# Delta rule stage: where half-turn 1 is prepared, which banks the z tiles use, and where the dilated product's first tile and the readout's roots stand

## The diff under test

There are four edits.

The preparation of half-turn 1 moves: its PE and ACT parts (`values_turn`, `attn_decays`, `attn_exp`, `grow_decays`, `grow_exp`, `keys_turn`, `queries`) stand within the inverse, at steps 8, 13 and 18, its five DVE operations (`values`, `mask_attn`, `keys`, `weigh_attn`, `weigh_queries`) behind the last step. The waits for banks follow: `product5` of half-turn 0 waits for `keys` of half-turn 1, `change5` for `attn_exp` and `values`.

The z tiles alternate between `dr_acc` and `bank[1][0]`, which stands as dr_bank01 in the listing. Six of their pieces now stand in half-turn 0 (`first_turn`).

The first tile of the dilated product gets a Flow of its own, `dp`, in the delta rule's block: three pieces behind `old_state` of the last half-turn, two behind `new_values`, three behind `read_out`. `f1` has five tiles.

The roots have two buffers, so `root(1)` stands ahead of all norms in ACT's order, and `TIMES` is shorter.

```diff
-def delta_rule(K, qkv, by_token, spare, cst, joins, make_flow):
+def delta_rule(K, qkv, by_token, spare, cst, joins, make_flow, make_next, next_out):
...
-        flow = make_flow(c, [c.enter_context(nc.psum_tensor("dr_acc", [P, LAT], F32))])
+        acc = [c.enter_context(nc.psum_tensor("dr_acc", [P, LAT], F32))[:, :], bank[1][0]]
+        flow = make_flow(c, acc)
...
+        def take_next(act, f, i):
+            act.wait_ge(old_full[0], TURNS)
+            act.wait_ge(f.mm_done, i + 1)
+            f.took(nc.scalar.activation(next_out, f.out(i), ACT.Copy), i)
+        following = make_next(c, acc, [(0, take_next)], flow)
+
+        def keys_bank(pe, piece):
+            pe.wait_ge(kend_in[0], 1)
+        flow.ahead = ({flow.kt: (0,)}, keys_bank)
...
                 at("solve", 0, step)
-                yield 0.7
+                if step == 8:
+                    at("values_turn", 1)
+                    at("attn_decays", 1)
+                    at("attn_exp", 1)
+                if step == 13:
+                    at("grow_decays", 1)
+                    at("grow_exp", 1)
+                if step == 18:
+                    at("keys_turn", 1)
+                    at("queries", 1)
+                yield 0.9
+            at("values", 1)
+            at("mask_attn", 1)
+            at("keys", 1)
+            at("weigh_attn", 1)
+            at("weigh_queries", 1)
+            yield 9.0
...
-                if m > 0:
+                if m > 1:
                     at("values_turn", m)
...
-        with_low, with_begin, with_solve = 2, 5, 37
+        with_low, with_begin, with_solve, first_turn = 2, 5, 34, (1.0, 2.0, 4.5, 5.5, 7.5, 8.5)
...
+                 + [back + t for t in first_turn] + even(flow.slots - real, back + 9.5, back + 16))
+        last = [drain + t for t in (1.2, 2.5, 4.0, 6.2, 8.0, 10.2, 10.6, 11.0)]
+        order = merged([end - length for end, length in zip(ends, lengths)], slots,
+                       last + even(following.slots - len(last), ends[-1], ends[-1] + 1))
...
     def product5(G, s):
...
                     if s or G:
                         pe.wait_ge(kend_in[1 - G], earlier(G, s))
+                        if s == 0:
+                            pe.wait_ge(*flow.freed(flow.n - 2))
                     else:
                         pe.wait_ge(low_exp[0], TURNS)
+                        pe.wait_ge(kend_in[1], 1)
...
-        self.roots = c.enter_context(nc.sbuf_tensor("no_roots", [P, Q, LAT], F32))
+        self.roots = [c.enter_context(nc.sbuf_tensor("no_roots", [P, Q, LAT], F32))[:, :, :], roots]
...
-            if b:
-                act.wait_ge(self.normed, b * Q)
...
-            if 12 <= n < 16:
+            if n == 11:
+                root(1)
+            if 12 <= n < 20:
                 upper(n - 12)
-            if n == 17:
-                root(1)
-            if 20 <= n < 24:
-                upper(n - 16)
...
-                f1 = Flow(K, c, "dp0", A["da0"], 6, DT, h_hi, h_lo, 0, LAT, copy_out(K, groups[0], ACT.Copy), [],
+                f1 = Flow(K, c, "dp0", A["da0"][P:, :], 5, DT, h_hi, h_lo, 0, LAT, copy_out(K, groups[0][:, 1:, :], ACT.Copy), [],
```

More of the change, by code:

```diff
@@ L3090, in delta_rule @@
         found = ends[3 * HALVES + 5 + BLOCK - 1]
+        back = ends[3 * HALVES + 5 + BLOCK]
+        turn_pieces = (len(ends) - 3 * HALVES - 6 - BLOCK) // (HALVES + 1)
+        drain = ends[-1 - turn_pieces]
         flow.low_turns = [4] * flow.n
-        with_low, with_begin, with_solve = 2, 5, 37
+        with_low, with_begin, with_solve, first_turn = 2, 5, 34, (1.0, 2.0, 4.5, 5.5, 7.5, 8.5)
         real = flow.n * flow.kt
         slots = (even(with_low, 3.0, made_low) + even(with_begin, made_low, begun)
-                 + even(with_solve, begun, found - 0.7)
-                 + even(real - with_low - with_begin - with_solve, found - 0.6, found - 0.1)
-                 + even(flow.slots - real, found + 0.5, found + 10))
-        order = merged([end - length for end, length in zip(ends, lengths)], slots)
+                 + even(with_solve, begun, found - 0.2)
+                 + even(real - with_low - with_begin - with_solve - len(first_turn), found + 0.1, back - 0.1)
+                 + [back + t for t in first_turn] + even(flow.slots - real, back + 9.5, back + 16))
+        last = [drain + t for t in (1.2, 2.5, 4.0, 6.2, 8.0, 10.2, 10.6, 11.0)]
+        order = merged([end - length for end, length in zip(ends, lengths)], slots,
+                       last + even(following.slots - len(last), ends[-1], ends[-1] + 1))
         with K.block() as block:
@@ L3102, in _ @@
                 weave([], flow.sp(sp))
+                weave([], following.sp(sp))
             @block.gpsimd
@@ L3203, in _ @@
                                        "grow_exp": grow_exps, "xt_in": xt_ins, "xl5": xl5, "xl6": xl6,
-                                       "values_out": values_out, "out": out}), flow.act(act))
+                                       "values_out": values_out, "out": out}), flow.act(act), following.act(act))
             @block.vector
@@ L3793, with __init__ @@
     Q = 4
-    TIMES = (0.3, 1.2, 2.1, 3.0, 4.0, 4.9, 5.8, 6.7, 8.5, 9.5, 10.5, 12.5, 14, 15.5, 17, 18.5, 19.5, 24, 25, 27, 28.5,
-             30, 31.5, 33, 34.5)
-    def __init__(self, K, c, o, z, weights, hi, lo):
+    TIMES = (0.3, 1.2, 2.1, 3.0, 4.0, 4.9, 5.8, 6.7, 8.5, 9.5, 10.5, 12.5, 14, 15.5, 17, 18.5, 20, 21.5, 23, 24.5, 26)
+    def __init__(self, K, c, o, z, weights, hi, lo, roots):
         nc, Q = K.nc, self.Q
@@ L3821, in root @@
                 at = (b * Q + m) % 6 * LAT
-                nc.scalar.activation(self.roots[:, m:m + 2, :], self.ps[:, at:at + 2 * LAT].rearrange(
+                nc.scalar.activation(self.roots[b][:, m:m + 2, :], self.ps[:, at:at + 2 * LAT].rearrange(
                     "p (q t) -> p q t", q=2), ACT.Ln, bias=self.K.eps[:, 0:1], scale=1.0 / P).then_inc(self.logged, 1)
             act.wait_ge(self.logged, 2 * b + 2)
-            nc.scalar.activation(self.roots[:, :, :], self.roots[:, :, :], ACT.Exp, scale=-0.5).then_inc(self.rooted, 1)
+            nc.scalar.activation(self.roots[b], self.roots[b], ACT.Exp, scale=-0.5).then_inc(self.rooted, 1)
         def upper(m):
@@ L3884, in dve @@
                 square(n)
-            if 11 <= n < 15:
+            if 11 <= n < 19:
                 norm(n - 11)
-            if 13 <= n < 17:
+            if 13 <= n:
                 lower(n - 13)
-            if 19 <= n < 23:
-                norm(n - 15)
-            if 21 <= n:
-                lower(n - 17)
             yield
@@ L4065, in flow_of_h, with make @@
         def flow_of_h(name, w, n, on_act, on_dve, nxt, extra=""):
-            def make(c, acc):
-                return Flow(K, c, name, w, n, DT, h_hi, h_lo, 0, LAT, on_act, on_dve, nxt, extra, acc=acc)
+            def make(c, acc, take=None, after=None):
+                return Flow(K, c, name, w, n, DT, h_hi, h_lo, 0, LAT, on_act if take is None else take, on_dve, nxt, extra,
+                            acc=acc, after=after)
             return make
@@ L4078, in second @@
             delta_rule(K, qkv, by_token, x, masks, joins,
-                       flow_of_h("dz", A["dn_z"], DT - 1, copy_out(K, z[:, 1:, :], ACT.Copy), [], (A["da0"], DT)))
+                       flow_of_h("dz", A["dn_z"], DT - 1, copy_out(K, z[:, 1:, :], ACT.Copy), [], (A["da0"], DT)),
+                       flow_of_h("dp", A["da0"], 1, [], [], (A["da0"][P:, :], DT)), groups[0][:, 0, :])
         with ExitStack() as rd:
@@ L4088, in second @@
                           (A["da1"], DT), acc=acc, after=f1, ready=[[(r.lo_done, k + 1)] for k in range(DT)])
-                step, begin2 = 6.9, 6 * 6.9
-                order = merged(even(f1.slots, 0, 7 * step), even(f2.slots, begin2, begin2 + (DT + 1) * 5.75), r.TIMES)
+                step, begin2 = 6.9, f1.n * 6.9
+                order = merged(even(f1.slots, 0, (f1.n + 1) * step), even(f2.slots, begin2, begin2 + (DT + 1) * 5.75), r.TIMES)
                 with K.block() as block:
```

24 lines of the change are left out of this document (13 added, 11 removed).

## The computation

```python
# h: 512 tokens x 1024; proj = h @ w_in, split into the delta rule's q, k, v, z, beta, a and the attention's q, k, v, z ...
lmat  = where(strict, (k_beta @ k.T) * decay, 0)            # per chunk of 64 and head, here worked in chunks of 128
t_inv = triangular_solve(eye + lmat, eye)                    # the inverse
u, w  = t_inv @ v_beta, t_inv @ (k_beta * exp(gc))
a_qk  = (q @ k.T) * decay
def step(state, xs):                                         # one chunk after the other
    v_new = u - w @ state
    o     = q_dec @ state + a_qk @ v_new
    state = state * g_last + k_dec.T @ v_new
    return state, o
y_a = rms_norm(o, dn_norm_w) * silu(z)                       # the readout; z = h @ w_z
y_a = y_a @ w_proj_a
qb, kb, vb = h @ w_qb, h @ w_kb, h @ w_vb                    # the dilated attention's first products
```

## Baseline

| | before |
|---|---|
| median of 3 runs | 2542.52 us |
| the profiled execution | 2543.22 us |
| its span, first to last instruction | 2541.4 us |
| mean granted clock of TensorE | 0.989 |
| PE busy | 2437.8 us (96%) |
| DVE busy | 1614.9 us (64%) |
| ACT busy | 989.0 us (39%) |

### Its profile

How to read it: one execution, slowest core, us unless ns; L and a number is a source line. 1 busy time by engine, 2 the same in 40 slices (tenths; PEclk the granted TensorE clock), 3 DMA queues, 4 the chain that set the end, 5 groups by cost and what they waited for, 6 DMA issues and landing times. The chain is left out here.

```text
span 2541.4 us, 35350 instructions
## 1 busy us (share of the span) xinstructions
PE 2437.8 (96%) x14241; PEld 2066.7 (81%) x14241; DVE 1614.9 (64%) x2653; ACT 989.0 (39%) x1376; POOL 184.7 (7%) x201
## 2 busy tenths in 40 slices
PE   8998999999999999999999999999999899989998
PEld 3887788888888888885667998997778797777787
DVE  5887697666677676634444774764796676344744
ACT  5225565432211222235544331333454245244633
POOL 0110011000000000001100000000251000000000
PEclk9999999999999999999999999999999999999999
DMA  7650011323344333221103444432222201212232
GB/s 263 199 175 26 18 34 51 116 76 99 98 143 135 98 100 109 89 79 41 42 1 108 129 141 138 130 117 77 85 81 69 63 2 57 93 54 71 82 101 91
DMA packets 69621, 233.96 MB, mean 92 GB/s; under 512 B 12001, under 2 KB 16609, under 8 KB 68946
## 3 DMA queue, kind: packets, MB, share of 16 engines
q1 hardware_dynamic: 48706, 173.17, 21.2%
q0 software_dynamic: 15984, 57.94, 7.2%
q10 hardware_dynamic: 4768, 0.59, 0.1%
HBM read 227.74 MB, written 3.15 MB: 91 GB/s over the span
## 5 line engine op out<-in xcount | busy, mean ns | idle before, releaser
L399 DVE TENSOR_TENSOR w_lo<-w_raw,w_hi 128x1024 fp32r<-128x1024 f32 (+2 forms) x253 | 323.1, 1277 | 317.9 <-ACT w_hi L341 316.4
L341 ACT ACTIVATE w_hi<-w_raw 128x1024 fp32r<-128x1024 f32 (+4 forms) x284 | 298.1, 1050 | 252.4 <-PE late_acc L489 89.9
L489 PE MATMUL mid_acc<-mid_h_hi,w_hi 128*128 128x258 f32 x832 | 279.4, 336 | 1.5 <-DVE mid_od_fq L657 1.0
L489 PE MATMUL mid_acc<-mid_h_hi,w_lo 128*128 128x258 f32 x832 | 279.0, 335 | 0.0
L489 PE MATMUL mid_acc<-mid_h_lo,w_hi 128*128 128x258 f32 x832 | 277.1, 333 | 0.0
L489 PE MATMUL late_acc<-late_h_hi,w_hi 128*128 128x258 f32 x704 | 199.2, 283 | 0.0
L489 PE MATMUL late_acc<-late_h_hi,w_lo 128*128 128x258 f32 x704 | 198.4, 282 | 0.0
L489 PE MATMUL late_acc<-late_h_lo,w_hi 128*128 128x258 f32 x704 | 197.7, 281 | 0.0
L489 PEld LDWEIGHTS mid_acc<-mid_h_hi,w_hi 128*128 128x128 f32 x832 | 157.3, 189 | 19.3 <-issue 2.4
L489 PEld LDWEIGHTS mid_acc<-mid_h_lo,w_hi 128*128 128x128 f32 x832 | 157.5, 189 | 18.6 <-issue 1.2
L489 PEld LDWEIGHTS mid_acc<-mid_h_hi,w_lo 128*128 128x128 f32 x832 | 156.8, 189 | 16.1
(11 more groups left out here) (559 smaller groups left out, 5922.4 us busy)
## 6 DMA issues: line engine op xcount, KB each, us to landing
w_raw<-in_up SPq DMA_DIRECT2D x88, 512.0 KB, 3.5
mid_side_raw<-in_ada_t POOLq DMA_DIRECT2D x48, 512.0 KB, 3.8
w_raw<-in_down SPq DMA_DIRECT2D x32, 704.0 KB, 4.1
qvz_side_raw<-in_ada_t POOLq DMA_DIRECT2D x32, 512.0 KB, 4.1
w_raw<-in_dn_qkv SPq DMA_DIRECT2D x26, 512.0 KB, 3.5
late_side_raw<-in_ada_t POOLq DMA_DIRECT2D x24, 512.0 KB, 4.2
w_raw<-in_da SPq DMA_DIRECT2D x18, 512.0 KB, 3.5
w_raw<-in_ev_qvz SPq DMA_DIRECT2D x16, 512.0 KB, 4.2
```

The costliest lines, as they stand in the source:

```text
L341: nc.scalar.activation(K.whi[:, g % 2, 0:width], K.raw[:, g % 2, 0:width], ACT.Copy).then_inc(K.hi_done, 1)
L399: nc.vector.tensor_tensor(K.wlo[:, g % 2, 0:width], K.raw[:, g % 2, 0:width], K.whi[:, g % 2, 0:width].bitcast(F32), ALU.subtract).then_in ...
L489: last = nc.tensor.matmul(self.acc[i % len(self.acc)][:, at:at + width], left[:, j, cols], right[k][:, moving:moving + width], start=((i, ...
```

## Measured

Run time stayed within half a per cent, up by 0.22%.

The changed kernel takes 2546.88 us (median of 14 runs, 2544.72 to 2551.41), the kernel before 2541.73 us on the same chip (14 runs). The ratio is 1.0022, 95% interval 1.0014 to 1.0030: 5.2 us slower, where 2.0 us slower was forecast. The changed kernel itself was measured in this one group of runs only. The profiled execution took 2546.8 us, its span is 2545.0.

The account below looks back on a forecast made before the run. TensorE, busy for 96% of the span, was taken as the bound. Half-turns and transfers -1.2, drain +3.0, readout -1.4 and its clock fall +1.6 gave +2.0 us: 2544.5 us as a median, range 2538.5 to 2549.0.

Parts of the forecast that it names:

- The transfers behind the inverse: Between inverse and half-turn 0: return transfers issued earlier, so product 5 starts 1.7 us sooner, bounds 0.7 to 2.2.
- the rival "slower": At the new gaps: half clock lasts longer, 2547.9 us, or 2548.9 with the return transfer held; chance 0.10.
- DVE's five operations cost nothing: Behind the inverse's last step: 3.0 us of added operations fill DVE's idle time, free if returns land after 2004.
- Half-turn 0: Six z pieces make it 10.9 us instead of 8.8, +2.1 (bounds 1.8 and 3.0), plus 1.2 for the clock.
- Half-turn 1: Without its preparation it takes 9.8 us at full clock, against 14.2 before; 1.6 us charged for the clock.
- The clock: Falls to half behind PE's gaps: 1.2 us at half-turn 0, 1.6 at half-turn 1, 1.6 in the readout.
- The rival of the long form: At both new gaps: half clock lasts longer, each costing 1.7 us more, 2547.9 us; chance 0.10 including a held transfer.
- The drain: Behind the last half-turn: eight pieces of the dilated product start the next block 3.0 us later, bounds 2.5 and 3.6.
- The readout: PE waits 4.9 us for w_lo of tile 4; second product 1.4 us earlier, clock +1.6, together +0.2.
- The rival without a stall: In the readout: DVE gets ahead, no stall or fall, part 6 is -6.4 us, total 2537.9 us; chance 0.13.

Follow-up runs that it names:

- experiment 2: Changed kernel with five of the six z pieces of half-turn 0 put ahead of its product 5; ratio 1.0009 to the kernel before.
- the first set of due times: Changed kernel with the readout's last seven due times altered, w_lo of tile 4 behind two heads instead of five; ratio 1.0001 to the kernel before.
- the repeated run: Changed kernel with readout due times reordered, weight load held and five z pieces ahead of product 5, measured a second time; 2532.64 us, ratio 0.9967.
- experiment 5: Kernel before with only half-turn 1 prepared within the inverse, z tiles on two banks and z pieces in half-turn 0; 2543.07 us, ratio 1.0008.
- the repairs without the tile: Changed kernel with due times reordered, load held, five z pieces moved, and the dilated product's first tile back in the readout; ratio 0.9973.

## Afterwards

### Why the prediction came out as it did

The total was inside the range, but at its slow side, and one step failed. The forecast gave 0.73 to a difference that can't be told from none, within 0.2%, and 0.13 to more than that on the slow side; the measured 0.22% is just past this line, and its interval (0.14% to 0.30%) lies on both sides of it.

1. **The transfers behind the inverse: wrong.** Forecast -1.7 us, measured +0.43. I saw that a load of 512 KB would start close to ScalarE's issue, and allowed it half a microsecond. With the load held the blocks landed 2.40 us behind the issue, without it 4.81: it cost 2.4 us. With it held, product 5 came 8.65 us behind the spill issue, 2.0 less than before and within the forecast's bounds; so the rest of that step stood, and the load's term was five times too small. The gain lay outside the bounds given for this step, 0.7 to 2.2; the rival "slower" had the held transfer, at 1.0 us. The text had the times: w_lo of tile 6 done at 2003.8, the return issued at about 2003.2, both in the time of the trace before.
2. **DVE's five operations cost nothing: half right.** DVE had the time. But the w_lo behind them released a load: before it was issued 0.9 us behind the spill issue (at 2000.78), now 3.9, onto the return transfers.
3. **Half-turn 0: right.** 12.33 against 10.9 and 1.2 for the clock. The two terms were each off by some 0.4, in opposite directions, so that the sum is better than its parts: the fall cost 1.7 (experiment 2), which leaves 1.8 for the six pieces, forecast 2.1. The idle stretch in front was 5.5 us where I had 3.5.
4. **Half-turn 1: right.** 11.62 against 9.8 and 1.6. Where the clock did not fall it took 10.06 to 10.08 us.
5. **The clock: right** at all three places of this trace. That there were three of three is partly luck: behind the same wait of 2.04 us half-turn 1 ran without a fall in two of the later traces. The rival of the long form, a fall that lasts 6 us and more instead of 3 to 4, did not come in the changed kernel, but it did in others: half-turn 0 took 13.49 us with the first set of due times, half-turn 1 12.92 in the repeated run, the readout 43.55 with the load held.
6. **The drain: right**, 3.06 against 3.0.
7. **The readout: right.** 4.84 against 4.9 us of wait, +0.17 against +0.2. The rival without a stall was the one that showed what the change could have been: with the order mended the part gives 6.4 us, as that rival said.

With +0.43 in the place of the failed -1.7, the sum would be off by 0.4 us from the +4.48 of the traces. The other 0.7 us up to the measured 5.2 is inside what the runs can tell.

### What to carry to other kernels

When work is put in front of an instruction that only releases a buffer, follow the buffer: what is fetched into it, when that is issued now, and which waited-for transfer runs at that time. When a due-time table is changed on one engine, read the order of every engine that shares a buffer or a bank with it: each repair here needed two of them. Compare traces by landmarks within the changed stage, since what lies ahead of it moved by up to 7.5 us from trace to trace.

### What the runs showed of the hardware

- Two small return transfers (32 KB each) beside a weight load of 512 KB issued 0.3 us behind them landed after 4.8 us in the changed kernel and after 4.5 to 5.6 in seven traces of that order; with the load held, after 2.2 to 2.5 in six.
- The lower granted clock came behind 2.04 or 2.05 us of idle time of PE in most traces (11.4 to 12.9 us for half-turn 1 in the changed order), and not in two (10.06, 10.07), with the same rows around it. In the one trace in which PE was kept busy there, it did not come. An idle stretch of this length is thus enough for a fall, and does not always bring it.
- A longer wait isn't sure to bring one either: behind the wait of 2.94 or 2.96 us far behind the stage, the clock stayed at 1.00 in four of fourteen traces. With the falls it had 0.66 or 0.72 over the 5 us behind the wait.
- The drain of experiment 5 shows a fall behind waits of 1.3 us and less, so keeping the waits short is not a sure guard. The same wait of 1.3 us brought none in the kernel before and in the repairs without the tile.
- One fall costs 1.3 to 1.6 us in a stretch that PE fills, the long form 2.5 to 2.9.
